# When the token sums of a seven-product matmul are made, beside the second RMS norm of a decoder layer

**Profile.** How to read it: one execution, slowest core, us unless ns; L and a number is a source line. 1 busy time by engine, 2 the same in 40 slices (tenths; PEclk the granted TensorE clock), 3 DMA queues, 4 the chain that set the end, 5 groups by cost and what they waited for, 6 DMA issues and landing times.

```text
span 790.7 us, 11974 instructions
## 1 busy us (share of the span) xinstructions
PE 782.2 (99%) x4670; PEld 666.1 (84%) x4670; DVE 457.6 (58%) x895; ACT 309.4 (39%) x552; POOL 105.3 (13%) x75
## 2 busy tenths in 40 slices
PE   9999999999999999999999999999999999999996
PEld 7878899889878787788888888999999998888885
DVE  5935432645766876657527698666666655422347
ACT  6212155243646566642316352333323323222235
POOL 1301000000000000002200671433333300000000
PEclk9999999999999999999999999999999999999999
DMA  7931345340311111145331533333333334222202
GB/s 236 346 121 54 107 93 148 73 122 4 108 54 54 54 54 42 41 146 145 134 109 75 139 106 107 107 106 106 106 106 105 93 127 155 106 107 106 106 1 106
DMA packets 101274, 83.32 MB, mean 105 GB/s; under 512 B 16960, under 2 KB 94832, under 8 KB 101232
## 3 DMA queue, kind: packets, MB, share of 16 engines
q1 hardware_dynamic: 100992, 82.46, 34.9%
q10 hardware_dynamic: 240, 0.29, 0.1%
HBM read 77.44 MB, written 5.29 MB: 105 GB/s over the span
## 4 chain that ended last, share of the span: by engine, by line
PE 98%; DMA 0%; ACT 0%; issue 0%; DVE 0%; ACTq 0%; DVEq 0%
PE bank L1699 28%; PE bank L1700 28%; PE bank L1701 28%; PE bank L1932 2%; PE bank L1951 2%; PE bank L1919 2%; PE bank L1833 1%; PE bank L1874 1%; PE bank L1855 1%; PE bank L1796 1%; PE bank L1740 1%; PE bank L1946 1%; PE bank L1746 0%; PE bank L1749 0%; PE bank L1723 0%; PE bank L1886 0%
## 5 line engine op out<-in xcount | busy, mean ns | idle before, releaser
L1023 DVE TENSOR_TENSOR w_lo<-w_raw,w_hi 128x2048 fp32r<-128x2048 f32 (+2 forms) x29 | 64.5, 2225 | 79.8 <-ACT w_hi L660 79.8
L1699 PE MATMUL bank<-n_hi,w_hi 128*128 128x512 f32 x272 | 108.8, 400 | 0.0
L1701 PE MATMUL bank<-n_hi,w_lo 128*128 128x512 f32 x272 | 106.1, 390 | 0.0
L1700 PE MATMUL bank<-n_lo,w_hi 128*128 128x512 f32 x272 | 106.0, 390 | 0.0
L1699 PE MATMUL bank<-h_hi,w_hi 128*128 128x512 f32 (+1 forms) x272 | 99.5, 366 | 0.8 <-issue 0.8
L1700 PE MATMUL bank<-h_lo,w_hi 128*128 128x512 f32 (+1 forms) x272 | 99.1, 364 | 0.0
L1701 PE MATMUL bank<-h_hi,w_lo 128*128 128x512 f32 (+1 forms) x272 | 99.0, 364 | 0.0
L660 ACT CAST w_hi<-w_raw 128x2048 fp32r<-128x2048 f32 (+2 forms) x29 | 53.6, 1848 | 61.8 <-PE bank L1701 51.0
L1699 PE MATMUL bank<-w_hi,a_hi 128*128 128x512 f32 (+1 forms) x180 | 69.2, 385 | 0.0
L1700 PE MATMUL bank<-w_lo,a_hi 128*128 128x512 f32 (+1 forms) x180 | 69.2, 384 | 0.0
L1701 PE MATMUL bank<-w_hi,a_lo 128*128 128x512 f32 (+1 forms) x180 | 69.2, 384 | 0.0
(11 more groups left out here) (287 smaller groups left out, 1598.8 us busy)
## 6 DMA issues: line engine op xcount, KB each, us to landing
w_raw<-in_w_ffn_in_dram SPq DMA_DIRECT2D x44, 512.0 KB, 5.1
w_raw<-in_w_in_dram SPq DMA_DIRECT2D x37, 512.0 KB, 4.8
w_raw<-in_w_ffn_out_dram SPq DMA_DIRECT2D x22, 512.0 KB, 3.7
w_raw<-in_w_out_dram SPq DMA_DIRECT2D x8, 512.0 KB, 3.7
w_raw<-in_w_in_dram SPq DMA_DIRECT2D x12, 256.0 KB, 4.5
xs<-in_x_dram SPq DMA_DIRECT2D x4, 512.0 KB, 4.9
wck_k<-in_w_ck_dram SPq DMA_DIRECT2D x1, 2048.0 KB, 11.9
wck_v<-in_w_cv_dram SPq DMA_DIRECT2D x1, 2048.0 KB, 13.6
```

Of the source, the lines that this page charges most:

```text
L1023: dve.tensor_tensor(wlo[u % 2][:, 0:n], raw[u % 2][:, 0:n], whi[u % 2][:, 0:n].bitcast(F32), ALU.subtract).then_inc(lo_done, 1)
L1699: pe.matmul(dst, w[0], x_[0], start=start, stop=False)
L1700: pe.matmul(dst, w[0], x_[1], start=False, stop=False)
L1701: return pe.matmul(dst, w[1], x_[0], start=False, stop=stop)
```

**Old kernel.**

| what | value |
|---|---|
| median of 3 runs | 792.53 us |
| the profiled execution, its own time | 792.53 us |
| its span in the profile | 790.7 us |
| TensorE matmuls | 782.2 us busy (99%) |
| TensorE weight loads | 666.1 us (84%) |
| VectorE | 457.6 us (58%) |
| ScalarE | 309.4 us (39%) |
| GpSimd | 105.3 us (13%) |

**Reference program.**

```python
def rmsnorm(x, g):
    xf = x.astype(jnp.float32)
    y = xf * lax.rsqrt(jnp.mean(xf * xf, axis=-1, keepdims=True) + EPS)
    return (y * g.astype(jnp.float32)).astype(x.dtype)

def reference(...):
    for l in range(DEPTH):
        ...
        x = x + (merged @ w_out[l]).astype(x.dtype)
        h = rmsnorm(x, norm_ffn[l])
        gt, up = jnp.split(h @ w_ffn_in[l], 2, axis=-1)
        x = x + ((jax.nn.silu(gt) * up) @ w_ffn_out[l]).astype(x.dtype)
    return rmsnorm(x, norm_final)
```

**Modification.** GpSimd no longer waits for the inverse root ahead of its three sums. VectorE makes T1 straight behind the inverse root, ahead of the copy of the spread row and of the first activations, where it was made behind the first two activations. The splits of the four sums are taken with T1 first, and VectorE makes their low parts ahead of the activation of the third tile (`ffn_in_act(1, 0)`) in place of behind it. The arithmetic is the same.

```diff
@@ GpSimd
             pool.wait_ge(h_lo, 2 * TT)
-            pool.wait_ge(r_ready, 2)
             h_f, l_f, t_f = hhi[:].bitcast(F32), hlo[:].bitcast(F32), t7
@@ ScalarE
             def parts_of_t():
                 act.wait_ge(x2_out, 16)
+                act.wait_ge(t1_made, 3)
+                act.copy(thi[:, 0], t7[:, 0]).then_inc(t_hi, 1)
                 for n, b in enumerate((2, 1, 3)):
                     act.wait_ge(t_made, n + 1)
                     act.copy(thi[:, b], t7[:, b]).then_inc(t_hi, 1)
-                act.wait_ge(t1_made, 3)
-                act.copy(thi[:, 0], t7[:, 0]).then_inc(t_hi, 1)
@@ VectorE
-            def parts_of_t():
-
-                dve.wait_ge(t_made, 3)
-                for n, b in enumerate((2, 1, 3, 0)):
-                    dve.wait_ge(t_hi, n + 1)
-                    dve.tensor_tensor(tlo[:, b], t7[:, b], thi[:, b].bitcast(F32), ALU.subtract).then_inc(t_lo, 1)
+            def parts_of_t(n):
+
+                for b in ((0,), (2, 1, 3))[n]:
+                    dve.wait_ge(t_hi, (1, 3, 2, 4)[b])
+                    dve.wait_ge(t_made, 3)
+                    dve.tensor_tensor(tlo[:, b], t7[:, b], thi[:, b].bitcast(F32),
+                                      ALU.subtract).then_inc(t_lo, 1)
@@ VectorE
             rsqrt(st[:, 1, 0:4], st[:, 1, 4:8], st[:, 3, 0:4], st[:, 3, 4:8], (r_ready, 2))
             link(dve.tensor_scalar(rhalf[:, 1, :], st[:, 3, 0:4], 0.5, None, ALU.mult))
-            spread_r(1, 4)
-            ffn_in_act(0, 0)
-            ffn_in_lo(0, 1)
-            ffn_in_act(0, 1)
-            ffn_in_lo(1, 0)
             t1 = t7[:, 0]
             dve.tensor_tensor(t1, hhi[:, 0:4, 256:512].bitcast(F32), hhi[:, 0:4, 0:256].bitcast(F32),
                               ALU.subtract).then_inc(t1_made, 1)
...
             dve.tensor_tensor(t1, t1, hlo[:, 0:4, 0:256].bitcast(F32), ALU.subtract).then_inc(t1_made, 1)
+            spread_r(1, 4)
+            ffn_in_act(0, 0)
+            ffn_in_lo(0, 1)
+            ffn_in_act(0, 1)
+            ffn_in_lo(1, 0)
+            parts_of_t(0)
+            parts_of_t(1)
             ffn_in_act(1, 0)
             ffn_in_lo(1, 1)
-            parts_of_t()
             plain_lo(0)
             ffn_in_act(1, 1)
             sums_lo(0)
```

**Outcome.** The kernel now needs 1.5% more time.

The changed kernel takes 805.76 us (median of 4 runs, 804.5 to 806.15) beside 793.37 us of the kernel before: a ratio of 1.0152, with a 95% interval of 1.0131 to 1.0173, or 12.4 us more. The profiled execution took 805.92 us, its span is 804.1 us.

A forecast was written before the change was run, and what follows sets the result against it. TensorE was taken as the limit: the next tile starts at 466.6 instead of 454.24, 12.4 us later, with nothing regained behind, so 792.5 + 12.4 = 805 us, range 798.5 to 808.5.

The forecast's parts named there:

- What bounds it: TensorE, 99% busy, sets the end; its one wait of 0.78 us caps the gain, and nothing behind gives a loss back.
- The turns: VectorE and GpSimd alternate, one instruction each, when both read two SBUF operands; the inverse root ends at 456.5 instead of 441.7.
- Which tiny instructions are held: In the inverse root's chain of a dozen, nine with two SBUF operands each let in a GpSimd instruction of 2.4 us.
- TensorE's stop: At the spread of the inverse root, wanted at about 445.3, TensorE stops for 11 us.
- T1 ahead of the copy: T1's three instructions, 1.22 us each, precede the spread row's copy: it starts at 460.3, not 446.05; next tile at 466.6.
- The second case: Tiny instructions pass, root on time; T1 waits three turns to 454.4, low weights at 462.2: about 8 us, 800.5.

**Why the prediction was right.**

**The main cause: GpSimd no longer waited for the inverse root, and its long instructions then held up VectorE's chain of tiny ones.** With that one wait taken away and nothing else changed, the kernel took 803.75 us beside 793.11, 10.6 us more; the whole change took 805.76 beside 793.37, 12.4 us more. In the changed kernel the twelve instructions of the inverse root took 14.7 us in place of 2.4, and TensorE stood still for 10.2 us, waiting to spread it over the partitions; with the wait alone taken away it stood still for 10.2 us too. With GpSimd's instructions cut into halves of the same total, and the wait away, the stop shrank to 2.7 us and the kernel took 796.25 us. So what counts is the length of one GpSimd instruction; if the engines had only shared a bandwidth, the same elements would have cost the same.

Point by point. T1 is VectorE's own sum of three instructions, the copy is that of the spread inverse root, and the next tile is the one that TensorE starts behind it. The low split is VectorE's subtraction that makes the low weights just ahead of the inverse root, the last thing that starts before the change acts. The profiled execution after the change was 1.74 us late there already; where it is said, this is taken off.

- **What bounds it: right.** The prediction said that TensorE sets the end, that at most its one wait of 0.8 us could be won, and that nothing behind gives a loss back. From the next tile to the end both kernels need 336.5 us. With T1 early and GpSimd started behind it, the short wait shrank to 0.2 us, and the kernel took 792.35 us beside 792.76: not more than those 0.8 us.
- **The turns: right in kind and in number.** The prediction said that VectorE and GpSimd take turns, one instruction each, that six GpSimd instructions get in ahead of the end of the inverse root, and that it ends at 456.5 instead of 441.7. Six did, and it ended at 457.42, or 455.7 less the 1.74 us. This agrees with the Trainium skill, SBUF — State Buffer, Who interferes with whom: a VectorE instruction with two SBUF inputs contends with a GpSimd instruction that reads SBUF, and the pair of ports that they share is an exclusive lock.
- **Which tiny instructions are held: wrong, and by luck without a price.** It named the nine with two SBUF operands, one turn each. The first held one is a TENSOR_SCALAR with one SBUF operand (2.37 us), and every second instruction passes freely in 0.16 us. Six of the twelve were held, and six GpSimd instructions happened to be left, so nine turns would have come to the same. With the halved instructions more were left (GpSimd went on until 460.2, the root ended at 448.2), and again six were held and not nine.
- **TensorE's stop: 11 us forecast, 10.2 measured.** The inverse root came some 0.8 us sooner than forecast.
- **The clock: left out.** The granted clock fell during the stop, and it came back at 460.9. From the spread to the seventh matmul behind it, 3.42 us passed in place of 1.83: a term of 1.6 us that the prediction doesn't have. It hardly shows in the total, because TensorE had to wait for the low weights of the next tile anyway. That second wait, which came to some 2 us in the forecast (low weights at 466.6, TensorE ready at 464.4 or so), shrank to 0.4 us.
- **T1 ahead of the copy: right in its times, too dear in its price.** The copy was forecast at 460.3 and the tile at 466.6; less the 1.74 us they came at 459.6 and 465.9. In the forecast T1's place makes the second wait of some 2 us; measured, that wait was 0.4 us, since the slow matmuls filled most of it. The medians put 2.0 us between the whole change and the wait alone gone (805.76 and 803.75), but the two profiles, from the start of the same low split to the end, only 0.1 us (365.3 and 365.2); the rest is no larger than the difference between executions of one kernel (792.48 to 794.73 before). So the wait alone is 11.5 of the 11.7 us by which the profiles differ. With GpSimd started behind T1, and the low parts of the sums at their old place, T1's early place is free: 792.35 us beside 792.76.
- **The second case, that the root comes through on time and T1 takes the turns:** it was given 8 us. It isn't what the change does, but a kernel with the wait put back and T1 left early comes near it: the root was on time, T1 took 9.98 us in place of 3.7, and the kernel took 799.78 us, 6.7 us more.

That the sum of 12.4 us was met to 0.1 us is luck: the stop was forecast 0.8 us too long, the clock's 1.6 us were left out and took the place of most of the second wait, and the profiles, without their unlike starts, differ by 11.7 us (365.3 against 353.7). The mechanism was right in the main, and the size to within a microsecond.

**What to carry to other kernels.**

A wait that looks needless may keep a long GpSimd instruction away from a dependent chain of short VectorE ones. A link of such a chain can be held for the length of one GpSimd instruction (here six of twelve were), so count the links and the GpSimd instructions that are left and price them at that length; the chain's own time, 2.4 us here, says little. If the two must overlap, put GpSimd beside VectorE work that TensorE doesn't wait for, or cut its instructions short. Work moved into idle time is free only if the other engine doesn't begin in the same gap, and work moved ahead of an activation inherits the latest of its inputs, as the low parts of the sums did when these ended at 467.5 us: with GpSimd started behind T1, the kernel took 802.22 us with the low parts ahead of the third tile's activation and 792.35 us with them behind it.

**What the runs showed of the hardware that was not expected.**

- VectorE instructions of one SBUF operand were held too: the TENSOR_SCALAR on 4 float32 values took 2.37 us beside GpSimd and 0.17 us without, the int32 one 2.24 us. The Trainium skill, SBUF — State Buffer, Who interferes with whom, names tensor_scalar among the operations that can enter the modes with two ports and then can contend with GpSimd; that these two were held agrees, but no row shows the mode.
- With tiny instructions the order is not one for one. A held instruction ends some 0.03 us after GpSimd's (447.54 and 447.51), the next tiny one starts at 447.57 and passes, and GpSimd's own next instruction, at 447.59, is not held by it: it takes 2.35 us. Large ones did take turns one for one: with T1 and GpSimd started together, T1's three instructions took 3.3 to 3.4 us each in place of 1.22.
- TensorE's clock fell in some of its stops and not in another. The granted clock in windows of 5 us after the change (from and to, us, busy us and instructions of PE, PEld, DVE, ACT and POOL, granted clock, DMA share, GB/s):

```profile
445.00:450.00 5.00, 2.24 (x10) 1.51 (x9) 4.83 (x6) 0.00 (x0) 4.78 (x3) 1.00 0.60 172
450.00:455.00 5.00, 0.00 (x0) 0.00 (x0) 4.86 (x5) 0.00 (x0) 4.83 (x3) 0.56 0.00 0
455.00:460.00 5.00, 2.52 (x8) 2.24 (x9) 4.83 (x5) 0.00 (x0) 2.20 (x1) 0.50 0.01 3
460.00:465.00 5.00, 5.00 (x21) 4.04 (x21) 4.04 (x6) 2.24 (x2) 0.00 (x0) 0.92 0.00 0
```

0.50 is 1.2 GHz of 2.4. The stops of 10.2, 6.8 and 5.8 us (the whole change and the wait alone gone, GpSimd behind T1 in the changed kernel, the wait put back) all brought the clock down to that level, and the matmuls behind them started 0.43 us apart and not 0.23. The stop of 2.7 us (the halved instructions) left it at 1.00 throughout. The Trainium skill, TensorE: Matmul & The Clock Gate, What's actually happening, gives the same two levels and ties the lower one to an idle array.
